# Gate and up projections of the first two layers as 2x2 block products, seven in place of eight

### What does this kernel compute?

```python
for i in range(DEPTH):                      # 2 layers
    h = rms_norm(x, norm_mix_w[i])
    proj = jnp.einsum("bld,de->ble", h, w_in[i])
    ...                                     # attention and state-space mixer
    x = x + jnp.einsum("ble,ed->bld", mixed, w_out[i])
    h = rms_norm(x, norm_ffn_w[i])
    g = jnp.einsum("bld,df->blf", h, w_gate[i])
    u = jnp.einsum("bld,df->blf", h, w_up[i])
    x = x + jnp.einsum("blf,fd->bld", jax.nn.silu(g) * u, w_down[i])
```

### What does the change do?

In the first two layers the feed-forward part goes in chunks of 4, 6, 6 and 6 tiles in place of thirds of 8, 8 and 6. The first chunk's gate and up groups are computed as before. In the three others each group (two tiles of features, 1024 x 256 weights, by 1024 x 512 inputs) is cut into 2 x 2 blocks and computed by Winograd's form of Strassen's scheme: seven block products in place of eight, each of 512 x 128 weights by 512 x 256 inputs. A block product is 4 x 3 = 12 matmuls with 256 columns, so a group is 84 of them; 9 tile pairs x 2 (gate and up) x 2 layers = 36 groups are computed so. GpSimd makes the four sums of weight blocks that a group needs (each 128 x 512 elements); ScalarE and VectorE split seven blocks (3584 elements a row) where they split 2048. The inputs are normalised ahead of the products, once a layer, and their four sums are made on GpSimd. One product serves all four quarters of the result: ScalarE copies it out of PSUM, and VectorE adds it to what the others leave in three banks, in five additions of 256 columns a group. Down groups load and split only the columns that they use (1024 or 1536 of 2048).

At the start of the program the first parameters and the first two input tiles are issued on ScalarE's queue, the remaining parameters behind the weights, and one block of statistics goes ahead of the making of tables. In the second block of layers the order of the work is unchanged.

```diff
--- before.py
+++ after.py
 THIRDS = (8, 8, 6)
+CHUNKS = (4, 6, 6, 6)
...
+        w_all = [sb(f"w_all{s}", [P, 7 * BLOCK]) for s in range(2)]
+        w_raw = [w_all[s][:, 2 * BLOCK:6 * BLOCK] for s in range(2)]
...
@@ SyncE and ScalarE, first transfers @@
-            sp.dma_start(par_a[:, :, :], params_a).then_inc(par_in, 16)
             for k in range(KT):
                 cols = first_cols(k)
                 sp.dma_start(w_raw[k // 4][:, cols], weights[k // 4][:, cols]).then_inc(first_in[k], 16)
-                sp.dma_start(residual[:, k, :], x_in[:, k, :]).then_inc(x_arrived[k], 16)
+                if k >= 2:
+                    sp.dma_start(residual[:, k, :], x_in[:, k, :]).then_inc(x_arrived[k], 16)
             sp.dma_start(cst[:, :], consts).then_inc(consts_in, 16)
+            sp.dma_start(par_a[:, 0, A_CW:NA], params_a[:, 0, A_CW:NA]).then_inc(consts_in, 16)
+            sp.dma_start(par_a[:, 1, :], params_a[:, 1, :]).then_inc(consts_in, 16)
...
+            act.dma_start(par_a[:, 0, 0:A_CW], params_a[:, 0, 0:A_CW]).then_inc(par_in, 16)
+            for k in range(2):
+                act.dma_start(residual[:, k, :], x_in[:, k, :]).then_inc(x_arrived[k], 16)
...
@@ ScalarE @@
+            def seven_a(g):
+                s = g % 2
+                act.wait_ge(w_sums_a, ORDER[g] + 1)
+                act.wait_ge(bank_done, 2 * (g - 2) + (1 if g - 2 in ORDER else 2))
+                nc.scalar.activation(w_hi[s][:, :], w_all[s][:, 0:4 * BLOCK], ACT.Copy).then_inc(a_hi_done, 1)
+            def seven_b(g):
+                s = g % 2
+                act.wait_ge(w_sums_b, ORDER[g] + 1)
+                act.wait_ge(bank_done, 2 * (g - 2) + 2)
+                nc.scalar.activation(e_hi[s][:, :], w_all[s][:, 4 * BLOCK:7 * BLOCK], ACT.Copy).then_inc(w_hi_done, 1)
...
+                for chunk, n in list(enumerate(CHUNKS))[1:]:
+                    for idx in range(n):
+                        q, part = ORDER[g], 3 * (ORDER[g] // 2)
+                        if 0 < idx < n - 1:
+                            seven_a(g + 1)
+                        act.wait_ge(p1_done, q + 1)
+                        nc.scalar.activation(p1_copy[g % 2], bank[2 * (g % 2)][:, 0:HALF], ACT.Copy).then_inc(p1_copied, 1)
+                        if idx % 2 == 1:
+                            act.wait_ge(gate_part, q)
+                            act.activation(silu[lay][1][:, :], gate[lay][1][:, 1:SEQ + 1], ACT.Silu).then_inc(silu_part, 1)
+                        elif idx > 0:
+                            act.wait_ge(prod_done, f + 1)
+                            act.activation(act_hi[lay][:, idx - 1, :], up[lay][1][:, :], ACT.Identity).then_inc(act_hi_done, 1)
+                        if idx < n - 1:
+                            seven_b(g + 1)
+                        else:
+                            split_hi(g + 1)
+                        if idx % 2 == 1:
+                            act.wait_ge(gate_part, q + 1)
+                            act.activation(silu[lay][0][:, HALF:SEQ], gate[lay][0][:, 1 + HALF:1 + SEQ], ACT.Silu).then_inc(silu_part, 1)
+                        elif idx > 0:
+                            act.wait_ge(prod_done, f + 2)
+                            act.activation(act_hi[lay][:, idx - 2, :], up[lay][0][:, :], ACT.Identity).then_inc(act_hi_done, 1)
+                            f += 2
+                        if idx % 2 == 0:
+                            act.wait_ge(bank_done, done_with(g, 0))
+                            act.activation(silu[lay][0][:, 0:HALF], bank[2 * (g % 2)][:, 0:HALF], ACT.Silu).then_inc(bank_free[2 * (g % 2)], 1)
+                            act.drain().then_inc(silu_part, 1)
+                        g += 1
...
@@ VectorE @@
+            def seven_a(g):
+                s = g % 2
+                dve.wait_ge(a_hi_done, ORDER[g] + 1)
+                nc.vector.tensor_tensor(w_lo[s][:, :], w_all[s][:, 0:4 * BLOCK], w_hi[s][:, :].bitcast(F32), ALU.subtract).then_inc(a_ready, 1)
+            def seven_b(g):
+                s = g % 2
+                dve.wait_ge(w_hi_done, g + 1)
+                nc.vector.tensor_tensor(e_lo[s][:, :], w_all[s][:, 4 * BLOCK:7 * BLOCK], e_hi[s][:, :].bitcast(F32),
+                                        ALU.subtract).then_inc(w_ready, 1)
...
+                def first_sum(g):
+                    dve.wait_ge(p6_done, ORDER[g] + 1)
+                    dve.wait_ge(p1_copied, ORDER[g] + 1)
+                    nc.vector.tensor_tensor(u1[g % 2], bank[2 * (g % 2) + 1][:, 0:HALF], p1_copy[g % 2], ALU.add).then_inc(u1_taken, 1)
+                def second_sum(g):
+                    dve.wait_ge(p7_done, ORDER[g] + 1)
+                    nc.vector.tensor_tensor(u2, bank[2 * (g % 2) + 1][:, 0:HALF], p1_copy[g % 2], ALU.add).then_inc(u2_taken, 1)
+                    dve.drain()
+                def quarter_22(g, to):
+                    nc.vector.tensor_tensor(to, bank[z_bank(g)][:, 0:HALF], u2, ALU.add).then_inc(c22_taken, 1)
+                def quarter_21(g, to):
+                    j = 2 * (g % 2) + 1
+                    dve.wait_ge(p4_done, ORDER[g] + 1)
+                    nc.vector.tensor_tensor(to, bank[j][:, 0:HALF], p1_copy[g % 2], ALU.add).then_inc(bank_free[j], 1)
+                def quarter_12(g, to):
+                    dve.wait_ge(bank_done, done_with(g, 1))
+                    nc.vector.tensor_tensor(to, bank[z_bank(g)][:, 0:HALF], u1[g % 2], ALU.add).then_inc(z_free[g % 2], 1)
...
+                def last_quarter_rows(g, f):
+                    quarter_21(g, gate_or_up(g)[1][:, 0:HALF])
+                    if ORDER[g] % 2 == 0:
+                        dve.drain().then_inc(gate_part, 1)
+                    else:
+                        dve.drain()
+                        dve.wait_ge(silu_part, 3 * (ORDER[g] // 2) + 2)
+                        nc.vector.tensor_tensor(ups[1][:, :], ups[1][:, :], silus[1][:, :], ALU.mult).then_inc(prod_done, 1)
+                    quarter_12(g, gate_or_up(g)[0][:, HALF:SEQ])
+                    if ORDER[g] % 2 == 0:
+                        dve.drain().then_inc(gate_part, 1)
+                    else:
+                        dve.drain()
+                        dve.wait_ge(silu_part, 3 * (ORDER[g] // 2) + 3)
+                        nc.vector.tensor_tensor(ups[0][:, HALF:SEQ], ups[0][:, HALF:SEQ], silus[0][:, HALF:SEQ], ALU.mult).then_inc(prod_done, 1)
+                def first_quarter(g):
+                    j = 2 * (g % 2)
+                    dve.wait_ge(silu_part, 3 * (ORDER[g] // 2) + 1)
+                    dve.wait_ge(bank_done, done_with(g, 0))
+                    nc.vector.tensor_tensor(ups[0][:, 0:HALF], bank[j][:, 0:HALF], silus[0][:, 0:HALF], ALU.mult).then_inc(bank_free[j], 1)
+                def pair_lo(f, tile0):
+                    for n, j in enumerate((1, 0)):
+                        dve.wait_ge(act_hi_done, f + n + 1)
+                        nc.vector.tensor_tensor(act_lo[lay][:, tile0 + j, :], ups[j][:, :], act_hi[lay][:, tile0 + j, :].bitcast(F32),
+                                                ALU.subtract).then_inc(act_ready, 1)
...
+                for chunk, n in list(enumerate(CHUNKS))[1:]:
+                    for idx in range(n):
+                        if idx > 0:
+                            second_sum(g - 1)
+                            quarter_22(g - 1, gate_or_up(g - 1)[1][:, HALF:SEQ])
+                        if 0 < idx < n - 1:
+                            seven_a(g + 1)
+                        first_sum(g)
+                        if idx > 0:
+                            last_quarter_rows(g - 1, f)
+                        if idx < n - 1:
+                            seven_b(g + 1)
+                        else:
+                            split_lo(g + 1)
+                        if idx % 2 == 0 and idx > 0:
+                            pair_lo(f, idx - 2)
+                            f += 2
+                        if idx % 2 == 1 and idx + 1 < n:
+                            first_quarter(g)
+                        g += 1
...
+                norm_stats(2 * lay)
                 tables(par, A["a_table"], [(A_QN, HD ** -0.5), (A_KN, 1.0)], C_ROPE, 2)
                 nc.vector.tensor_copy(mix_scale[:, 4:8], par[:, A_SSDN:A_SSDN + 4])
                 dve.wait_ge(aux_in, 16)
                 nc.vector.tensor_tensor(both_w[:, :], par_a[:, 0, A_FIN:A_FIN + KT], par_b[:, 0, B_MIX:B_MIX + KT], ALU.mult)
-                norm_stats(2 * lay)
...
@@ GpSimd @@
+            def weight_sums(g):
+                s = g % 2
+                s1, s2, a11, a12, a22, a21, s4 = (w_all[s][:, n * BLOCK:(n + 1) * BLOCK] for n in range(7))
+                pool.wait_ge(w_in[s], 16 * (g // 2))
+                nc.gpsimd.tensor_tensor(s1, a21, a22, ALU.add)
+                pool.drain()
+                nc.gpsimd.tensor_tensor(s2, s1, a11, ALU.subtract).then_inc(w_sums_a, 1)
+                nc.gpsimd.tensor_tensor(a21, a11, a21, ALU.subtract)
+                pool.drain()
```

(105 more changed lines are left out.)

326 lines of the change are left out of this document (257 added, 69 removed).

### Where does the old version spend its time?

The page is one execution under the profiler, slowest core; times in us unless marked ns, Lnnn a source line. Parts: engine busy times, 40 slices in busy tenths (PEclk is TensorE's granted clock), DMA queues, the critical chain, the costliest instruction groups (busy, mean ns, idle before and its releaser), DMA issues.

```text
span 2435.3 us, 30942 instructions
## 1 busy us (share of the span) xinstructions
PE 2396.1 (98%) x12512; PEld 1977.0 (81%) x12512; DVE 1427.7 (59%) x1950; ACT 934.9 (38%) x1469; POOL 276.6 (11%) x199
## 2 busy tenths in 40 slices
PE   9999999999999999999999999999999999999999
PEld 8777888888877788888887778888888777888887
DVE  7876443435587643434566766555566776645554
ACT  5565322223456432222444753222234474322222
POOL 3013000001200300000232420000013202000000
PEclk9999999999999999999999999999999999999999
DMA  5210222223311122222221112322232101222222
GB/s 188 70 36 35 90 101 104 88 103 104 105 52 36 53 87 104 87 104 101 107 87 53 36 51 89 104 87 104 87 121 87 53 35 53 87 104 87 104 92 98
DMA packets 31102, 205.33 MB, mean 84 GB/s; under 512 B 3440, under 2 KB 3568, under 8 KB 7408
## 3 DMA queue, kind: packets, MB, share of 16 engines
q1 hardware_dynamic: 30960, 203.35, 23.7%
HBM read 201.24 MB, written 2.10 MB: 83 GB/s over the span
## 4 chain that ended last, share of the span: by engine, by line
PE 86%; DVE 8%; issue 1%; ACT 1%; DVEq 1%; POOL 1%; ACTq 0%; DMA 0%; SPq 0%
PE bank L1692 26%; PE bank L1694 25%; PE bank L1693 25%; PE bank L1828 2%; PE bank L1865 2%; PE bank L1889 2%; DVE a_conv L1107 1%; PE bank L1811 1%; DVE neg_max L1467 1%; PE bank L1876 1%; DVE b_p L1498 1%; PE bank L2323 1%; PE bank L2282 0%; DVE w_lo L831 0%; DVE a_pad L1098 0%
## 5 line engine op out<-in xcount | busy, mean ns | idle before, releaser
L831 DVE TENSOR_TENSOR w_lo<-w_raw,w_hi 128x2048 fp32r<-128x2048 f32 (+1 forms) x180 | 411.1, 2284 | 392.2 <-ACT w_hi L342 392.0
L1692 PE MATMUL bank<-h_ffn_hi,w_hi 128*128 128x512 f32 x1408 | 548.6, 390 | 0.0
L1694 PE MATMUL bank<-h_ffn_hi,w_lo 128*128 128x512 f32 x1408 | 547.8, 389 | 0.0
L1693 PE MATMUL bank<-h_ffn_lo,w_hi 128*128 128x512 f32 x1408 | 547.7, 389 | 0.0
L342 ACT ACTIVATE w_hi<-w_raw 128x2048 fp32r<-128x2048 f32 (+1 forms) x180 | 340.9, 1894 | 444.9 <-PE bank L1694 440.7
L1693 PEld LDWEIGHTS bank<-h_ffn_lo,w_hi 128*128 128x128 f32 x1408 | 264.4, 188 | 54.8
L1694 PEld LDWEIGHTS bank<-h_ffn_hi,w_lo 128*128 128x128 f32 x1408 | 264.3, 188 | 54.9
L1692 PEld LDWEIGHTS bank<-h_ffn_hi,w_hi 128*128 128x128 f32 x1408 | 264.4, 188 | 54.5
L1692 PE MATMUL bank<-act_hi,w_hi 128*128 128x512 f32 x704 | 273.9, 389 | 0.0
L1693 PE MATMUL bank<-act_lo,w_hi 128*128 128x512 f32 x704 | 273.9, 389 | 0.0
L1694 PE MATMUL bank<-act_hi,w_lo 128*128 128x512 f32 x704 | 273.9, 389 | 0.0
(11 more groups left out here) (334 smaller groups left out, 3465.8 us busy)
## 6 DMA issues: line engine op xcount, KB each, us to landing
w_raw<-weights SPq DMA_DIRECT2D x184, 1024.0 KB, 4.7
w_raw<-weights SPq DMA_DIRECT2D x4, 544.0 KB, 3.6
w_raw<-weights SPq DMA_DIRECT2D x8, 256.0 KB, 6.1
residual<-x_in SPq DMA_DIRECT2D x8, 256.0 KB, 6.2
x_out<-residual SPq DMA_DIRECT2D x8, 256.0 KB, 2.0
cst<-consts SPq DMA_DIRECT2D x1, 966.0 KB, 8.5
par_b<-params_b SPq DMA_DIRECT2D x1, 627.0 KB, 9.6
par_a<-params_a SPq DMA_DIRECT2D x1, 244.0 KB, 2.6
```

The costliest lines, as they stand in the source:

```text
L831: nc.vector.tensor_tensor(w_lo[s][:, cols], w_raw[s][:, cols], w_hi[s][:, cols].bitcast(F32), ALU.subtract).then_inc(w_ready, 1)
L1692: mm(out, ahi, bhi, start=start, stop=False)
L1693: mm(out, ahi, blo, start=False, stop=False)
L1694: return mm(out, alo, bhi, start=False, stop=stop)
```

### How long did it take before?

| | us |
|---|---|
| median of 3 executions | 2436.51 (2436.25 to 2437.92) |
| the profiled execution, its own time | 2437.09 |
| its span in the profile | 2435.3 |
| TensorE (PE) busy | 2396.1 (98%) |
| VectorE (DVE) busy | 1427.7 (59%) |
| ScalarE (ACT) busy | 934.9 (38%) |
| GpSimd (POOL) busy | 276.6 (11%) |

### What did the forecast say?

TensorE was taken to bound the feed-forward parts. The kernel before, less matmuls and opening, plus stalls: 2436.5 - 28.8 - 1.5 + 5 = 2411 us, with a range of 2402 to 2430.

### Did it help?

New time over old: 1.0068, so slower.

The changed kernel takes 2453.85 us (median of 6; 2449.51 to 2454.76), the kernel before 2436.84 us beside it. The ratio is 1.0068, with a 95% interval of 1.0058 to 1.0078: slower by 17 us, where 26 us faster had been forecast.

What follows compares the result with a forecast made beforehand.

Steps and rivals of the forecast that it cites:

- the price of the matmuls: Block products: 84 steps of 120.0 ns replace 48 of 226.7 ns, saving 0.80 us in each of 36 groups, 28.8 us.
- the opening: Start of the program: parameters and statistics earlier may give another 1 to 2 us, entered as 1.5 us.
- 5 us of stalls: Starts and ends of six chunks and the tightest groups: 4 to 6 us lost, entered as 5.
- VectorE at 9 to 11 us: Groups of seven products: VectorE's time a group with SBUF work stretched by GpSimd, close to the 10.08 us limit.
- GpSimd's part: Groups of seven products: four sums at 1.7 us each, 6.8 us a group, fitting alone into 10.08 us.
- the 7.5 us reckoned for it: VectorE's time a group, unstretched: 4.0 us of splits and some 3.5 us of additions, products, low parts and drains.
- The rival: Block products: GpSimd's sums hold VectorE at 1.7 times throughout, 15 us more, about 2450 us; slower by over 0.2% at 0.08.

### Why was the prediction wrong?

**The cause.** The change slowed the kernel because results that TensorE needs, VectorE's above all, came too late at a few moments: GpSimd's new additions and VectorE's instructions hold each other up, and new splits stood in VectorE's queue ahead of what TensorE wanted. It happened in two places of about equal size, the block products and the first chunk of each layer. The matmuls of the block products themselves saved what had been forecast. With the weight sums cut to 16 columns and the once-a-layer work on the inputs left out, the kernel took 2410.3 us, 26.5 us less than before. The weight sums on GpSimd cost 21.8 us of 2453.9 (2432.1 us with them cut alone), and the work on the inputs 23.3 us (2430.5 us without it).

**Right: the price of the matmuls.** The prediction took 0.80 us a group off, 28.8 us in all, by 84 steps of 120 ns against 48 of 227 ns. The step was 0.12 us, and with the weight sums on GpSimd cut to 16 columns six groups took 60.0 us, 10.0 us each. Of the 28.8 us, 2.3 us did not come through even with the weight sums narrow and the work on the inputs gone. Down stretches of 4 tiles took 23.0 us for 21.8 us of matmuls, and those of 6 tiles 33.1 for 32.6, where those of the kernel before took 43.5 for 43.5 and 32.6 for 32.6. In the stretch of 4 tiles TensorE waits 0.8 us for the low part of the last product of gate and up; what holds the one of 6 tiles up for 0.3 us is not shown. Together that is 5.2 us, and block products of 60.0 us a stretch in place of 60.5 gave 3.0 us back.

**Wrong, and the larger half: the work on the inputs was not priced.** The predicted time was the old one, less 28.8 us of matmuls and 1.5 us in the opening, plus 5 us of stalls; it had no term for what is done once a layer with the inputs, which cost 23.3 us. In the first chunk VectorE normalises the inputs (5.4 us), GpSimd sums them (10.7 us), and ScalarE and VectorE split seven blocks of 1024 elements, all beside four plain groups of 10.9 us and four down groups of only 5.4 us each. Timeline of the changed kernel, VectorE and then GpSimd:

```profile
276.24 0.69 DVE L1166 TENSOR_TENSOR a_up<-bank,rstd_bc 128x512 f32<-128x512 f32 x1
277.03 2.38 DVE L1169 TENSOR_TENSOR a_up<-a_up,a_silu 128x512 f32<-128x512 f32 x1
279.34 0.68 DVE L1166 TENSOR_TENSOR a_up<-bank,rstd_bc 128x512 f32<-128x512 f32 x1
280.12 2.15 DVE L1169 TENSOR_TENSOR a_up<-a_up,a_silu 128x512 f32<-128x512 f32 x1
282.19 5.73 DVE L1172 TENSOR_TENSOR a_act_lo<-a_up,a_act_hi 128x512 fp32r<-128x512 f32 x2
287.85 2.28 DVE L983 TENSOR_TENSOR w_lo<-w_all,w_hi 128x2048 fp32r<-128x2048 f32 x1
```

```profile
276.41 2.45 POOL L1905 TENSOR_TENSOR t_raw<-a_hn 128x1024 f32<-128x1024 f32 x1 [16.25 <-DVE a_hn L1221]
278.82 2.90 POOL L1906 TENSOR_TENSOR t_raw<-a_hn 128x1024 f32<-128x1024 f32 x1
281.88 2.69 POOL L1908 TENSOR_TENSOR t_raw<-a_hn,t_raw 128x1024 f32<-128x1024 f32 x1 [0.16 <-issue]
284.73 2.65 POOL L1910 TENSOR_TENSOR t_raw<-a_hn,t_raw 128x1024 f32<-128x1024 f32 x1 [0.16 <-issue]
```

Two products of 0.69 us each and two low parts, 1.5 us together, take 10.3 us beside these sums, while the reads from PSUM between them keep their 0.69 us. The last line of VectorE is the low part of the fourth plain group's weights; it ends at 290.1 us, and TensorE had stood since 286.3. Without the sums on GpSimd, all else kept, this split ended some 2 us before it was needed, and the plain groups took 45.4 us in place of 51.0 and 51.9. In the down groups the order of the queue cost as much. VectorE, after the low part of one down group:

```profile
307.25 4.62 DVE L1230 TENSOR_TENSOR t_lo<-t_raw,t_hi 128x1024 fp32r<-128x1024 f32 x4
311.79 3.49 DVE L1236 TENSOR_TENSOR d_lo<-a_hn,d_hi 128x1024 fp32r<-128x1024 f32 x3
315.20 1.51 DVE L1006 TENSOR_TENSOR residual<-bank,residual 128x512 f32<-128x512 f32 x2
316.85 1.23 DVE L983 TENSOR_TENSOR w_lo<-w_all,w_hi 128x1024 fp32r<-128x1024 f32 x1
```

The last line was wanted at 314.9 us and ended at 318.1. With the normalising put behind the low part of the fourth plain group's weights, and the last four of the seven splits put behind the low parts that the next down groups want, the kernel took 2434.7 us: 19.2 us came back by order alone, with no work left out.

**Right in kind, wrong in size: stalls in the groups of seven products.** The prediction saw that GpSimd and VectorE slow each other, put VectorE at 9 to 11 us beside the 10.08 us of a group, and then allowed only 4 to 6 us for all stalls. The weight sums alone cost 21.8 us. GpSimd's part, reckoned at 6.8 us a group, was 7.3 (264.3 us for 36 groups). The mean of a group was not the trouble: the four instructions that were stretched most cost VectorE 49 us more in 36 groups, 1.4 us a group, and with the 7.5 us reckoned for it that still fits. The trouble is when. The six stretches of seven products, 60.0 us long with the weight sums cut to 16 columns, lost 1.8 to 5.8 us each. Each has one wait of 1.6 to 2.1 us at the end of its third group, 11.2 us in all, where a sum that TensorE needs before it can go on in a PSUM bank stands in VectorE's queue behind stretched instructions (timeline of VectorE in the changed kernel, then at the same place in a stretch of the kernel with narrow weight sums; the last line is the sum that TensorE needs, 7.4 us behind the first in the one and 4.2 in the other):

```profile
453.84 1.31 DVE L1291 TENSOR_TENSOR a_up<-a_up,a_silu 128x256 f32<-128x256 f32 x1
455.49 2.43 DVE L1206 TENSOR_TENSOR e_lo<-w_all,e_hi 128x1536 fp32r<-128x1536 f32 x1 [0.34 <-ACT e_hi L567]
457.84 3.45 DVE L1304 TENSOR_TENSOR a_act_lo<-a_up,a_act_hi 128x512 fp32r<-128x512 f32 x2
461.22 0.41 DVE L1252 TENSOR_TENSOR sq_sum<-bank,sq 128x256 f32<-128x256 f32 x1
```

```profile
353.69 0.42 DVE L1291 TENSOR_TENSOR a_up<-a_up,a_silu 128x256 f32<-128x256 f32 x1
355.05 1.76 DVE L1206 TENSOR_TENSOR e_lo<-w_all,e_hi 128x1536 fp32r<-128x1536 f32 x1 [0.93 <-ACT e_hi L567]
356.73 1.29 DVE L1304 TENSOR_TENSOR a_act_lo<-a_up,a_act_hi 128x512 fp32r<-128x512 f32 x2
357.93 0.42 DVE L1252 TENSOR_TENSOR sq_sum<-bank,sq 128x256 f32<-128x256 f32 x1
```

The first stretch of each layer has two more waits in its first group, of 1.5 and 1.3 us, and they begin with a late weight sum. GpSimd makes the second group's sums beside VectorE's splits of the first group's weights, in 3.11 and 2.63 us where one takes 1.29 alone. ScalarE stands until they are there, and behind its split of them stand its copy of the first product and, on VectorE, the second group's split and the sum that TensorE waits for next (timeline of GpSimd, then of ScalarE, in the changed kernel):

```profile
328.67 3.11 POOL L1917 TENSOR_TENSOR w_all<-w_all 128x512 f32<-128x512 f32 x1 [0.18 <-issue]
331.93 2.63 POOL L1919 TENSOR_TENSOR w_all<-w_all 128x512 f32<-128x512 f32 x1
```

```profile
334.58 1.91 ACT L560 ACTIVATE w_hi<-w_all 128x2048 fp32r<-128x2048 f32 x1 [4.51 <-POOL w_all L1919]
336.40 0.36 ACT L610 ACTIVATE sq<-bank 128x256 f32<-128x256 f32 x1
```

TensorE went on at 336.8 us, with the end of the last line. So of the 5.8 us that the first layer's first stretch lost, 2.9 are waits behind a late sum and 2.0 a wait behind VectorE's stretched instructions; the rest is slower steps behind the waits.

With the weight sums narrow, and four additions on GpSimd beside them whose results nobody reads, the kernel took 2451.0 us, 18.9 more than without the additions: GpSimd's time is the cause, and not what it computes. Those additions also made later weight sums late, so that kernel does not tell the two ways apart.

**The rival had the right mechanism and the wrong form.** The prediction named one way to a slower kernel and gave it little weight: GpSimd's sums hold VectorE at 1.7 times its time throughout, and the kernel takes about 2450 us. The measured 2453.9 us is near, but by luck: in the block products the four instructions of VectorE that were stretched most rose by 9% to 60%, a group of VectorE's work still fitted, and half of the loss lay outside the block products.

**The clock.** The two standstills of the first chunk, of 3.7 and 3.1 us in each layer, each came with a stretch of 3.4 to 6.8 us in which the granted clock was 1.2 GHz; in the longest it fell while TensorE still stood. In the second layer's last stretch of block products the clock fell as well, behind a wait of 2.0 us, for 3.4 us, and that stretch took 64.0 us where the first layer's took 61.8. 3.4 us at that level cost 1.6 us with 512 columns: 8 steps of 0.43 us, which take 1.8 us at 2.4 GHz. The plain groups' loss of 5.6 us in the first layer is 3.9 us of waiting and 1.7 us of this.

**The opening gave nothing that can be seen.** 1 to 2 us had been expected from issuing parameters and statistics earlier. Up to the output projection of the first layer's mixer the kernel before took 187.2 us; the kernels with the changed opening took 186.3 to 188.2 us, from one execution to another.

### What carries over to other kernels?

A scheme that saves matmuls must be priced with its preparation, and stage by stage: ask for each piece which short stretch it falls in, what stands behind it in the queue, and when that is wanted. A mean that fits in a group says little where engines work in order. And adding on GpSimd is not free for VectorE: plan for the two to take turns, or let GpSimd work where VectorE reads from PSUM or waits.

### What did the runs show of the hardware?

By these lines GpSimd and VectorE did not share the time of their overlaps in proportion; one stood, near enough, while the other ran. A low part of 512 columns takes 0.69 us alone, and two took 5.73 us together beside two sums of 2.7 us each. The other way round, GpSimd's addition of 512 columns takes 1.29 us alone and took 3.33 us beside a split of VectorE (timeline of VectorE, then of GpSimd):

```profile
423.64 2.86 DVE L1200 TENSOR_TENSOR w_lo<-w_all,w_hi 128x2048 fp32r<-128x2048 f32 x1 [1.32 <-ACT w_hi L560]
426.43 2.84 DVE L1206 TENSOR_TENSOR e_lo<-w_all,e_hi 128x1536 fp32r<-128x1536 f32 x1
```

```profile
423.06 1.29 POOL L1919 TENSOR_TENSOR w_all<-w_all 128x512 f32<-128x512 f32 x1
424.31 3.33 POOL L1920 TENSOR_TENSOR w_all<-w_all 128x512 f32<-128x512 f32 x1
427.79 2.63 POOL L1922 TENSOR_TENSOR w_all<-w_all 128x512 f32<-128x512 f32 x1
```

The split begins while GpSimd adds, and ends 2.15 us after that addition, where 2.29 us is what it takes alone. The next addition ends 1.1 us after the split, where 1.29 us is its own time, and the next split ends 1.6 us after that addition, where 1.76 us is its own. Instructions of VectorE that read one operand from PSUM kept their time beside GpSimd: 418 ns with the full sums and 419 ns with narrow ones. The Trainium skill, on the page "SBUF — State Buffer", section "Who interferes with whom", says that a VectorE instruction with two inputs in SBUF contends with a GpSimd instruction that reads SBUF, that one with at most one input in SBUF does not outside the two-port modes, and that the shared pair of ports is "an exclusive lock". The trace agrees, to within 0.2 us, by the lines above.

The mean of 1188 ns for a low part of 512 columns in the kernel before's opening, which the prediction had read as a factor of 1.7, was a mixture. Timeline of GpSimd and VectorE in the kernel before:

```profile
20.65 1.54 POOL L1561 TENSOR_TENSOR sq_sum<-sq_sum,sq 128x512 f32<-128x512 f32 x1 [0.16 <-issue]
```

```profile
20.97 1.78 DVE L1049 TENSOR_TENSOR w_lo<-w_raw,w_hi 128x512 fp32r<-128x512 f32 x1
...
23.33 0.68 DVE L1049 TENSOR_TENSOR w_lo<-w_raw,w_hi 128x512 fp32r<-128x512 f32 x1
```

Beside GpSimd's addition it took 1.78 us and ended 0.56 us behind it; once the additions were over it took 0.68 us. That it ended about one own time behind the addition fits one standing while the other runs; the mean hides it.
